# Branch A's attention: the first map's scaling on GpSimd, the combination of the two maps one step later on VectorE

### What is the reference?

```python
def _diff_dense(q, k, v, lam, scale):
    def blk(qb):
        s = jnp.einsum('bqhid,bkhid->bhiqk', qb, k).astype(jnp.float32) * scale
        p = jax.nn.softmax(s, axis=-1)
        p = p[:, :, 0] - lam * p[:, :, 1]
        return jnp.einsum('bhqk,bkhd->bqhd', p.astype(v.dtype), v)
    return _from_blocks(lax.map(blk, _to_blocks(q)))
```

### Which lines change?

In branch A VectorE's `normalise` now ends with the reciprocals and the product of the second one with the negated factor, and signals GpSimd. GpSimd multiplies the first map's probabilities by their reciprocal, in place, and signals back. VectorE combines the two maps in a function of its own, `subtract_map`, one step later: for unit s-2 it stands in step s between the maximum of unit s's first map and that of its second. The other branches are as before.

```diff
--- before.py
+++ after.py
@@ -147,7 +147,7 @@
     units = [(br, j, t, hh) for br in "ABCD" for j in range(2) for t in range(TILES) for hh in range(2)]
     maps = [(u, m) for u, x in enumerate(units) for m in range(2 if x[0] == "A" else 1)]
     maps_of = [[g for g, (uu, _) in enumerate(maps) if uu == u] for u in range(len(units))]
-    NU, NM = len(units), len(maps)
+    NU, NM, NA = len(units), len(maps), sum(x[0] == "A" for x in units)
     NBAR = 5
 
     with ExitStack() as ctx:
@@ -322,6 +322,7 @@
         d_in, dv_ready, dv_out = sem("latent_weights_in"), sem("latent_values"), sem("latent_values_out")
         st_out = sem("states_out")
         s_ready, nm_ready, exp_done, p_ready = sem("scores"), sem("neg_max"), sem("exp_done"), sem("probs")
+        rc_ready, p0_scaled = sem("map_sums_inverted"), sem("first_map_scaled")
         t_ready, pt_ready, pv_done, o_done = sem("probs_turned"), sem("probs_t_out"), sem("pv_done"), sem("heads_out")
         sub_sq, sub_ss, sub_std = sem("sub_squares"), sem("sub_sums"), sem("sub_std")
         oh_ready, or_ready, yh_ready, yl_ready = (sem(n) for n in ("heads_high", "heads_split_of", "gated_high_of", "gated_low_of"))
@@ -1375,9 +1376,9 @@
                 nc.vector.tensor_tensor(target(kind, j)[:, 0:LAT], T1[0:parts, r % 2, :], T2[0:parts, :], ALU.add).then_inc(rope_done, 1)
                 dve.drain()
 
-            def maxima(l, u):
+            def maxima(l, u, gs):
                 br, j, t, hh = units[u]
-                for g in maps_of[u]:
+                for g in gs:
                     s = slice(g % 8, g % 8 + 1)
                     n = P * len(key_tiles(br, t))
                     at = 1024 * (g % 2)
@@ -1415,11 +1416,16 @@
                 if br != "A":
                     nc.vector.tensor_scalar(p0, p0, RC[:, s], None, ALU.mult).then_inc(p_ready, 1)
                     return
-                r0, r1 = RC[:, gs[0] % 8:gs[0] % 8 + 1], RC[:, gs[1] % 8:gs[1] % 8 + 1]
-                nc.vector.tensor_tensor(r1, r1, NLAM, ALU.mult)
-                nc.vector.tensor_scalar(p0, p0, r0, None, ALU.mult)
-                dve.drain()
-                nc.vector.scalar_tensor_tensor(p0, p1, r1, p0, ALU.mult, ALU.add).then_inc(p_ready, 1)
+                r1 = RC[:, gs[1] % 8:gs[1] % 8 + 1]
+                nc.vector.tensor_tensor(r1, r1, NLAM, ALU.mult).then_inc(rc_ready, 1)
+
+            def subtract_map(l, u):
+                br, j, t, hh = units[u]
+                g = maps_of[u][1]
+                n = P * len(key_tiles(br, t))
+                dve.wait_ge(p0_scaled, l * NA + u + 1)
+                nc.vector.scalar_tensor_tensor(PB[:, u % 3, 0, 0:n], PB[:, u % 3, 1, 0:n], RC[:, g % 8:g % 8 + 1],
+                                               PB[:, u % 3, 0, 0:n], ALU.mult, ALU.add).then_inc(p_ready, 1)
 
             def first8(of, blocks):
                 for b in blocks:
@@ -1488,7 +1494,11 @@
                 phase_end(dve, l, 1)
                 for s in range(NU + 1):
                     if s < NU:
-                        maxima(l, s)
+                        maxima(l, s, maps_of[s][0:1])
+                    if 2 <= s < NA + 2:
+                        subtract_map(l, s - 2)
+                    if s < NU:
+                        maxima(l, s, maps_of[s][1:])
                     if s >= 1:
                         normalise(l, s - 1)
                 phase_end(dve, l, 2)
@@ -1758,6 +1768,13 @@
                     pool.wait_ge(hi_ready, l * N_SPLIT + i * 4 + (m + 1))
                     nc.gpsimd.tensor_tensor(UB[:, k % 4, 1, :], WR[:, k % 4, D:SLOT], UB[:, k % 4, 0, :].bitcast(F32), ALU.subtract)
                     low(UR[:, m % 2, 1, :], WR[:, k % 4, 0:D], UR[:, m % 2, 0, :], split)
+
+                for u in range(NA):
+                    g = maps_of[u][0]
+                    n = P * len(key_tiles(*units[u][0:3:2]))
+                    pool.wait_ge(rc_ready, l * NA + u + 1)
+                    nc.gpsimd.tensor_scalar(PB[:, u % 3, 0, 0:n], PB[:, u % 3, 0, 0:n], RC[:, g % 8:g % 8 + 1], None,
+                                            ALU.mult).then_inc(p0_scaled, 1)
 
                 for k in range(2):
                     low_gate(0, k)
```

### What did one profiled run look like?

The page is one execution under the profiler, slowest core; times in us unless marked ns, Lnnn a source line. Parts: engine busy times, 40 slices in busy tenths (PEclk is TensorE's granted clock), DMA queues, the critical chain, the costliest instruction groups (busy, mean ns, idle before and its releaser), DMA issues.

```text
span 5194.2 us, 70128 instructions
## 1 busy us (share of the span) xinstructions
PE 5060.3 (97%) x26242; PEld 4206.2 (81%) x26242; DVE 3318.4 (64%) x7279; ACT 1738.8 (33%) x2726; POOL 1353.8 (26%) x906
## 2 busy tenths in 40 slices
PE   7999999999999999999999999999999999999999
PEld 4666899788888888888876668999888888888887
DVE  2865432149899876666648654320798899666666
ACT  3344432333333332222233443323333333322222
POOL 1300233234434421111113002332444434111111
PEclk9989999999999999999999899999999999999999
DMA  7100122556787788888820001222577787888886
GB/s 273 44 26 1 46 75 66 207 205 225 259 283 256 242 313 292 290 290 290 288 76 29 26 1 51 76 68 78 194 267 240 260 287 240 318 289 290 290 290 221
DMA packets 349901, 982.06 MB, mean 189 GB/s; under 512 B 31648, under 2 KB 101408, under 8 KB 346272
## 3 DMA queue, kind: packets, MB, share of 16 engines
q1 hardware_dynamic: 216000, 553.19, 32.1%
q0 software_dynamic: 74880, 276.86, 15.4%
q10 hardware_dynamic: 58720, 148.04, 7.3%
HBM read 829.43 MB, written 148.54 MB: 188 GB/s over the span
## 4 chain that ended last, share of the span: by engine, by line
PE 85%; DVE 7%; DMA 2%; ACT 2%; issue 1%; DVEq 1%; POOL 0%; ACTq 0%; POOLq 0%; SPq 0%
PE PS L943 27%; PE PS L900 24%; PE PS L513 18%; PE PS L924 4%; PE PS L656 3%; PE PS L684 3%; DVE AR L1354 2%; PE PS L668 1%; PE PS L626 1%; PE PS L502 1%; PE PS L887 1%; DVE AR L1375 1%; DVE SM L1393 1%; DMA gates_by_expert<-AR 1%; DMA WR<-in_wq 1%
## 5 line engine op out<-in xcount | busy, mean ns | idle before, releaser
L943 PE MATMUL PS<-HB,VR 128*128 128x512 f32 x6144 | 1393.2, 389 | 3.2 <-DVE HB L1671 3.2
L943 PEld LDWEIGHTS PS<-HB,VR 128*128 128x128 f32 x6144 | 1153.2, 188 | 244.0 <-issue 4.8
L900 PE MATMUL PS<-HR,UR 128*128 128x512 f32 x4128 | 1008.0, 398 | 0.0
L513 PE MATMUL PS<-HR,UR 128*128 128x320 f32 (+1 forms) x5952 | 914.0, 312 | 17.9 <-POOL UR L1714 9.6
L513 PEld LDWEIGHTS PS<-HR,UR 128*128 128x128 f32 x5952 | 884.1, 189 | 49.0 <-issue 32.4
L900 PEld LDWEIGHTS PS<-HR,UR 128*128 128x128 f32 x4128 | 764.4, 189 | 165.9
L1714 POOL TENSOR_TENSOR UR<-WR,UR 128x1024 fp32r<-128x1024 f32 x228 | 571.8, 2508 | 797.5 <-ACT UR L1093 511.5
L1658 DVE TENSOR_TENSOR VR<-HT,VR 128x1024 fp32r<-128x1024 f32 x256 | 313.8, 1226 | 455.7 <-ACT VR L1279 373.1
L1279 ACT CAST VR<-HT 128x1024 fp32r<-128x1024 f32 x256 | 268.8, 1050 | 961.1 <-PE PS L943 958.6
L900 PE MATMUL PS<-HR 128*128 128x512 f32 x2016 | 486.7, 394 | 0.0
L900 PEld LDWEIGHTS PS<-HR 128*128 128x128 f32 x2016 | 372.1, 188 | 73.6
(11 more groups left out here) (210 smaller groups left out, 6263.9 us busy)
## 6 DMA issues: line engine op xcount, KB each, us to landing
WR<-in_uT SPq DMA_DIRECT2D x256, 512.0 KB
HT<-in_vtab SPq DMA_DIRECT2D x256, 512.0 KB
activations<-AR ACTq DMA_DIRECT2D x256, 256.0 KB
gates_by_expert<-AR ACTq DMA_DIRECT2D x128, 512.0 KB, 3.4
HW<-activations SPq DMA_DIRECT2D x256, 256.0 KB
WR<-gates_by_expert SPq DMA_DIRECT2D x64, 1024.0 KB
AR<-in_ada SPq DMA_DIRECT2D x40, 1024.0 KB, 7.5
WR<-in_wgate SPq DMA_DIRECT2D x64, 640.0 KB, 3.9
```

Source lines behind the costliest of these rows:

```text
L513: last = pe.matmul(out(lo, hi), part(w, c), whole(h, c, lo, hi), start=start and i == 0, stop=stop and i == 2)
L900: last = pe.matmul(bank(n % 2), u_part(n, w)[:, c, :], HR[:, h, c, 0:LAT], start=c == 0 and i == 0, stop=c == DC - 1 and i == 2)
L943: last = pe.matmul(bank(d), VR[:, m % 4, w, P * d:P * d + P], HB[:, (m + 1) % 3, h, :], start=m == 0 and i == 0, stop=m == E1 - 1 and i == 2)
```

### How fast was the old version?

| what | value |
|---|---|
| time, median of 3 runs | 5190.64 us (5181.9 to 5194.68) |
| span of the profiled execution, the profile's own time | 5194.2 us |
| busy over the span: TensorE, VectorE, ScalarE, GpSimd | 97%, 64%, 33%, 26% |
| attention's part of branch A, layer 0: first scaling of a first map | at 303.1 us |
| maxima taken from 300 to 380 us | 38 (30 of 640 keys, 8 of 128), so 19 units in 80 us |
| TensorE, VectorE, ScalarE, GpSimd busy from 313 to 323 us | 10.0, 8.2, 5.6, 0 of 10 us |
| scaling of the first map on VectorE, 128x640, median | 546 ns |
| granted clock of TensorE, 313 to 333 us, 343 to 353 us, 363 to 383 us | 1.00, 0.50, 1.00 |
| GpSimd's 128x1024 subtraction elsewhere, median | 2397 ns |

### Faster or slower?

The edit cost 1.2% of the run time.

The changed kernel takes 5248.9 us (median of 4 runs, 5242.3 to 5253.4), the kernel before 5187.0 us beside it. The ratio is 1.0119, 95% interval 1.0103 to 1.0134: slower by 62 us.

A forecast was written before the change was run, and what follows sets the result against it. The prediction took branch A's step to become a closed ring from scores through maximum, combination and transposes to weighing. From 5190.6 us it added 35 for full steps, 6 for context units and 8 for the clock: 5240 us, range 5208 to 5285.

The forecast's parts named there:

- A ring of about 5.1 us, against 4.0: Branch A's full step: scores, maximum and negation, combination, hand-overs, transposes, weighing in series; 1.1 us more, 35 us over 32 steps.
- the 0.7 forecast for a context unit: Branch A's context units: 0.7 us more for each of 8, 6 us in all.
- GpSimd's work is hidden: Branch A's scaling on GpSimd: about 1.6 us for 640 columns, within almost 3 us that the step leaves it.
- the 0.55 us off VectorE: Branch A's first-map scaling leaves VectorE: at most 18 us over the full units of both layers.
- The clock may fall oftener: about 8 us: TensorE in branch A idles more, so its granted clock, already 0.50 in one stretch, may fall oftener: 8 us added.
- The strongest way to the other side, 5173 us: Transposes' wait fits into filler and second-map scores, VectorE's shorter step sets the pace, 18 us won; faster given 0.06.

### Why was the prediction right?

The forecast was slower by 50 us, 5240 us with a range of 5208 to 5285. The time is 5248.9 us, slower by 62.

**The main cause.** Branch A's work is cut into units, one head and one tile of 128 queries each, and step s of the pipeline makes the scores of unit s. The change puts VectorE's combination of the two maps of unit s-2 behind the first maximum of unit s, which needs that unit's scores, while TensorE does the transposes of s-2 right after these scores. So the transposes stand behind 0.82 us of maximum, its negation and 0.8 us of combination, and TensorE idles for what its filler matmuls don't cover, 1.3 us in a full step: the step grew from a mean of 4.03 us (3.74 and 4.31 in turn) to 5.21 at full clock and 6.78 where the clock fell. In the trace of the changed kernel TensorE's matmuls wait 37.0 us in all for the combination, before the change not at all. With TensorE's products of unit s-3 alone put into that wait, ahead of the transposes, the kernel took 5208.8 us (ratio 1.0040), so 41 of the 62 us were gone.

**A ring of about 5.1 us, against 4.0, so 35 us on 32 full steps and 6 on the context units.** The mechanism and the length are right: 5.21 us measured at full clock, in five steps of the changed kernel and in 13 once more filler kept the clock up. The count was rougher than it looks. The other steps, at the ends and around the short context units, took 3.7 to 7.7 us in that kernel, and the four around each pair of context units grew by about 1.2 us each, more than the 0.7 forecast for a context unit. The sum held nevertheless, in part by luck: the kernel with more filler lost 33 us, and it also rid itself of some 10 us at half clock that the kernel before has, so the ring costs about 40 us (an estimate) where 41 were forecast.

**GpSimd's work is hidden.** Right for the time, low in size. The scaling takes 1.89 us where 1.6 was estimated, and only 0.7 us were waited for it in the whole kernel. With VectorE scaling again and nothing else undone the kernel took 5267.1 us, no better. The slack was a property of the long ring, though: with the combination ahead of the first maximum GpSimd's 1.90 us stood in every full step, of 5.13 us, and the kernel took 5219.5.

**The sum counts nothing for the 0.55 us off VectorE.** Right. VectorE's busy time fell by 18 us and all of it turned to waiting; with the scaling given back to VectorE the step was 6.8 us as before.

**The clock may fall oftener: about 8 us.** This is the term that was mis-sized. TensorE idles 1.3 us in each full step before the transposes, and in most steps of layer 0 the granted clock then fell to 0.50, 1.2 GHz, for transposes and products, which took 3.57 us instead of 2.01. With four filler matmuls in place of one in the wait the clock stayed at 1.00 in nearly all steps and the kernel took 5219.5 us: 29 us less. Some 10 of these are a stretch at half clock that the kernel before has too, so the change's own clock cost is about 20 us, an estimate, more than twice the 8. The prediction had the half clock in the rows of the kernel before (0.50 from 343 to 353 us) and took it for an occasional thing; a gap that returns every step brought it back in most steps.

The Trainium skill's page "TensorE: Matmul & The Clock Gate" says in Part 1 that the clock is gated to half or passed in full by how busy TensorE has been, and under "HAM oscillation" that in a kernel whose matmuls wait for DMA at every tile the clock fell again at every tile. The traces here agree in part: 0.50 and 1.00 in turn within one step of 6.78 us, 1.00 throughout the ring once filler covers the wait, but in five steps of the changed kernel the same wait left the clock at 1.00.

**The strongest way to the other side, 5173 us, needed the wait to fit under the filler.** It didn't: the filler ended 1.3 us early. Where 1.24 us of products were put there as well, the wait of the transposes for the combination nearly vanished (8.2 us left of 90.7, weight loads and matmuls both counted), and the 18 us still weren't won; the kernel took 5201.2 us even with the scaling on VectorE. The second map's maximum stands behind the combination, so the next scores of that map start late (scores of 2.45 and 1.57 us instead of 1.90 and 1.29). That is how the trace reads; it wasn't tested alone.

### What carries over to other kernels?

Before an operation is moved to a later place on its engine, ask what the operation ahead of it in the new place waits for: that becomes a wait of everyone who needs the result, and if one of them stands behind the same producer in another engine's order, the step closes into a ring whose length is the sum of its parts. An offload that takes load off an engine wins nothing if the engine's new order makes others wait for it. When a change leaves TensorE a gap in every step, price the gap twice, once as itself and once as the work behind it at half the clock; filler in the gap shows which part is which, if the kernel before gets the same filler; here it didn't, and the split had to be estimated.

### What did the runs show of the hardware?

- The same ring ran at 5.21 us and at 6.78 us in one execution, with the same 1.3 us of idle time in each step. In five steps of layer 1 the granted clock stayed at 1.00, in most others it fell to 0.50 for about 3 us. What decides between them isn't settled. In branch A of layer 1 it made most of 10 us between the changed kernel and the one in which VectorE scales (98.6 and 108.3 us from the first combination to the last).
- GpSimd's scaling by a number per partition takes 1885 ns for 640 columns and 604 for 128, so 2.5 ns a column; VectorE's takes 546 and 278, so 0.52 ns a column. The Trainium skill's "GPSIMD Engine Reference", section 4.1, has operations with one input on GpSimd at roughly line rate. The measurement here differs and decides: for this operation on 640 columns GpSimd takes 3.5 times as long as VectorE.
- Where the two engines worked at the same time, VectorE's maximum wasn't seen to slow down: with the products put ahead of the transposes, ten of its maxima of 640 columns lay wholly under GpSimd's scaling (one from 325.52 to 326.34 us under 324.55 to 326.43) and took 823 to 825 ns, as the others did (823 on average). The maximum reads PSUM. VectorE's combination, which doesn't, never ran beside GpSimd's scaling in a full step of the changed kernel, so its 0.87 us say nothing of contention.
